# Another order at the boundary between two layers of a hybrid diffusion trunk

## The chip, the cores and the metric

The kernel runs on one core of a Trainium2 chip. The metric is the device time of one execution in microseconds (us), the median of several runs. Five engines work side by side, each through its own list of instructions in order: TensorE (PE, matrix products and transposes), VectorE (DVE), ScalarE (ACT), GpSimd (POOL) and SyncE (SP, which issues most of the transfers). They meet only through semaphores: an engine that reaches a wait stands still, and all that is listed behind the wait stands with it.

## The reference, cut to what matters

Two layers with separate weights run over 512 latent tokens and 128 context tokens of width 1024:

```python
h = rmsnorm(x, p['g_pre']) * (1.0 + scale) + shift
proj = h @ p['w_in']          # columns for mixers A, B, C, D
...
# A: gated delta rule in both directions, 4 heads of 128
qkv = silu(dwconv(pa[..., :3 * BR_W], conv_w))
g_all = -exp(a_log) * softplus(ab[:, 0] + dt_bias)     # decays
beta_all = sigmoid(ab[:, 1])
...
y = sum(gates * br, axis=2) @ p['w_out']
x = x + gate * rmsnorm(y, p['g_post'])
```

At the boundary, the end of layer one (y, its norm, the new x) meets the start of layer two (the norm of the new x, h, and the first columns of h @ w_in, which are mixer A's).

## The kernel before

All 640 tokens stay on the core, as five tiles of 128; tile 4 is the context. A product with fp32 accuracy is made of three passes over operands split in a high and a low part (h_hi, h_lo, w_hi, w_lo): high by high, high by low and low by high. A weight block of 128 columns comes by SP into a ring of two buffers (raw), ACT copies its high part (`split_hi`, L1544), DVE subtracts for the low part (`split_lo`, L2119), and PE multiplies it with h in 48 products of 320 tokens, into one of two PSUM buffers (psum_a). `project` (L747) can give such a block in pieces; `eighths` (L911) issues the pieces of a stretch of blocks. Helpers record most instructions, so L731 and L734 are all matmuls and transposes of PE, L1542 all of ACT's copies, and L2096 all of DVE's tensor-tensor work.

The order of each engine is written out by hand. At the end of layer one PE makes y in quarters of 256 columns per tile (`out_quarter`). For each tile ACT squares y (`y_squares`), DVE scales it (`y_gated`), POOL raises the mean square to the power -1/2, DVE adds (`x_added`), ACT squares the new x (`x_squares`), DVE takes the mean (`x_mean`), POOL the power again, and DVE normalizes (`x_normed`). PE then transposes the tile into PSUM (`turn_tile`, L1472), ACT applies scale and shift as eight activations of 128x128 (`modulated_tile`, L2032), and DVE makes h_hi and h_lo of it (`tile_split`, L2817), which signals `h_ready`. Tiles 0 to 2 hold more than the first 320 tokens, so PE multiplies the first two weight blocks of layer two with the first half of the tokens (`half_block(n, 0)`, L800) while tiles 3 and 4 are still on their way, and the gate columns too (`ab_half`). When all five tiles are there it does the second half.

Layer two's delta head starts with two strands. One is the gates: `ab_half`'s sums go through DVE (`ab_row`), five small products on PE (the fold, signal `ab_t`), DVE (`ab_v` 1), Exp and Ln on ACT (`ab_l`), DVE (`ab_v` 2), five more on PE (`gc_mm`), DVE (`ab_v` 3), three Exps on ACT (`gc_e`), DVE (`ab_done`). The other is the first head's q, k and v, weight blocks 0, 1 and 2: ACT takes a block from PSUM into a padded row (`A_take`), DVE convolves it (`A_convolve`, three instructions), ACT applies SiLU (`A_silu`), PE transposes it (`A_front`, L924), ACT copies the transposed tiles out (`A_front`, L1645). There is one padded row, so `A_take(0, 1)` waits for the first convolution. SiLU, Exp and Ln need different function tables on ACT, which an ACT_TABLE_LOAD puts in place.

Of the kernel before, what the change touches and what calls it, by code (L numbers as in the profile page):

```python
# [44 lines left out]
def program(nc, I, O):  # L45
# [3 lines left out]
    with ctx:  # L49
# [675 lines left out]
        def _(pe):  # L725
# [4 lines left out]
            def mm(out, l, r, start=True, stop=True):  # L730
                return T.matmul(out, l, r, start=start, stop=stop)  # L731
# [34 lines left out]
            for layer in range(DEPTH):  # L766
# [32 lines left out]

                def half_block(n, x):  # L800

                    of = slice(HALF * x, HALF * x + HALF)
                    out = psum_a[n % 2][:, 512 * x:512 * x + HALF]
                    pe.wait_ge(hi_ready.sem, hi_ready.at(1, n + 1))
                    for k in range(KT):
                        mm(out, w_hi[:, n, k, :], h_hi_v[:, k, of], k == 0, False)
                        mm(out, w_hi[:, n, k, :], h_lo_v[:, k, of], False, False)
                    pe.wait_ge(lo_ready.sem, lo_ready.at(1, n + 1))
                    for k in range(KT):
                        last = mm(out, w_lo[:, n, k, :], h_hi_v[:, k, of], False, k == KT - 1)  # L810
                    return last
# [71 lines left out]
                else:  # L883
                    pe.wait_ge(h_ready.sem, h_ready.at(1, TILES))
                    half_block(0, 1).then_inc(block_done.sem, block_done.step)
                    ab_half(1, 1).then_inc(ab_mm.sem, ab_mm.step)
                pe.wait_ge(ab_row.sem, ab_row.at(layer, 1))
                for t in range(TILES):
                    last = mm(M[:, AB_AT + 16 * t:AB_AT + 16 * t + 16], tmp640[0:32, 128 * t:128 * t + 128], fold_16[:, :])
                last.then_inc(ab_t.sem, ab_t.step)  # L890
                if layer:
                    half_block(1, 1).then_inc(block_done.sem, block_done.step)
                else:
                    piece(1)
                    piece(2)
                    piece(3)
                pe.wait_ge(ab_v.sem, ab_v.at(layer, 2))
# [200 lines left out]

                unit(0, 0, 2)
                for u in range(3):  # L1100
# [413 lines left out]
                out_quarter(3, 3).then_inc(out_second.sem, out_second.step)  # L1514
                out_quarter(2, 4).then_inc(block_done.sem, 2 * block_done.step)
                if layer == 0:
                    turn_tile(2)
                out_quarter(3, 4).then_inc(out_second.sem, out_second.step)
                if layer == 0:
                    pe.wait_ge(y_taken.sem, y_taken.at(0, 4))  # L1520
                    pe.wait_ge(h_ready.sem, h_ready.at(1, 3))
                    half_block(0, 0)
                    turn_tile(3)
                    half_block(1, 0)
                    turn_tile(4)
                    pe.wait_ge(ab_split.sem, ab_split.at(1, 1))
                    pe.wait_ge(ht_raw.sem, ht_raw.at(1, 4))
                    ab_half(1, 0)
# [3 lines left out]
        def _(act):  # L1532
# [21 lines left out]
            for layer in range(DEPTH):  # L1554
# [157 lines left out]
                if layer == 0:  # L1712
                    lam_exp(0)
                act.wait_ge(ab_v.sem, ab_v.at(layer, 1))
                A.activation(ab(9), ab(7), ACT.Exp, scale=-1.0)
# [3 lines left out]
                A.activation(ab(8), ab(8), ACT.Ln, bias=1.0).then_inc(ab_l.sem, ab_l.step)  # L1719
                A_take(0, 1)  # L1720
                act.wait_ge(ab_v.sem, ab_v.at(layer, 3))
                A.activation(ab(2), ab(8), ACT.Exp)
                A.activation(ab(3), ab(3), ACT.Exp)
                A.activation(ab(4), ab(7), ACT.Exp).then_inc(gc_e.sem, gc_e.step)
                A_hi(3)
                A_silu(0, 0, 2)
                A_take(0, 2)
# [304 lines left out]
                def modulated_tile(t):  # L2032
# [3 lines left out]
                    A.drain()  # L2036
                    for k in range(KT):
                        at = 1024 * (t % 2) + 128 * k
# [17 lines left out]
                else:  # L2056
# [7 lines left out]
                    modulated_tile(1)  # L2064
                    y_squares(3)
                    split_hi(1, 0, 0)
                    modulated_tile(2)
                    x_squares(3)
# [8 lines left out]
        def _(dve):  # L2077
# [68 lines left out]
            for layer in range(DEPTH):  # L2146
# [225 lines left out]
                V.tensor_copy(halves(tmp640[0:32, :]), banks(M, 1024)[0:32]).then_inc(ab_row.sem, ab_row.step)  # L2372
                A_lo(2)
                dve.wait_ge(ab_t.sem, ab_t.at(layer, 1))
                src = M[:, AB_AT:AB_AT + 80].rearrange("p (t d k h) -> p k d h t", t=5, d=2, k=2)
# [20 lines left out]
                tt(ab(3), ab(7), ab(8), ALU.subtract).then_inc(ab_v.sem, ab_v.step)  # L2396
                A_convolve(0, 1)
                dve.wait_ge(gc_e.sem, gc_e.at(layer, 1))
# [418 lines left out]
                def tile_split(t):  # L2817
# [5 lines left out]
                    tt(lo, f, hi.bitcast(f32), ALU.subtract).then_inc(h_ready.sem, h_ready.step)  # L2823

                out_lo(2)
                out_lo(3)
# [22 lines left out]
                else:  # L2849
# [16 lines left out]
                    tile_split(2)  # L2866
                    split_lo(1, 0, 0)
                    x_mean(3)
                    y_gated(4)
                    x_normed(3)  # L2870
                    x_added(4)
                    split_lo(1, 1, 1)
                    x_mean(4)
                    tile_split(3)
                    x_normed(4)
                    tile_split(4)
# [127 lines left out]
```

## Time and profile before

| | us |
|---|---|
| median of 3 runs | 2548.55 |
| the runs | 2547.03 to 2548.59 |
| the profiled execution, its own time | 2547.58 |
| span of its profile, first to last instruction | 2546.0 |
| TensorE's granted clock, mean over the span | 0.993 |

The profile is of one execution. A clock of 1.00 is the full 2.4 GHz, 0.5 is 1.2 GHz; a window's value is the mean over it. In the timelines a bracket tells how long the engine was idle before the instruction and what ended that; a pipelined matmul's length is longer than its distance from the next. Times there are from the start of the span. Layer two begins at about 1300.

### The profile page before, as it was taken

The page shows a single profiled execution, that of the slowest core. Times are in us where ns is not written, and L with a number is a line of the kernel's source. Part 1 is how long each engine was busy: PE and PEld are TensorE (multiplying, and loading weights), DVE is VectorE, ACT ScalarE, POOL GpSimd, SP SyncE. Part 2 cuts the span into 40 slices and gives each one's busy share as a digit, 9 for nine tenths or more (in the row PEclk, how much of TensorE's full clock was granted, in tenths as well). Part 3 has the DMA queues.
Part 4 walks back from the last instruction along what each step waited for, and adds up shares of the span by engine and source line. Part 5 has one row for each costly group of instructions (what it writes and reads, how often), then busy time and mean ns, then how long its engine had stood idle before and what let it go on. Part 6 is the DMA issues. An engine that isn't in the chain of part 4 may idle for free. (4 is left out here: it accounts for less than half of the span.)

```text
span 2546.0 us, 56136 instructions
## 1 busy us (share of the span) xinstructions
PE 2450.6 (96%) x23072; PEld 2336.7 (92%) x23072; DVE 1340.0 (53%) x2343; ACT 990.6 (39%) x1909; POOL 321.6 (13%) x398
## 2 busy tenths in 40 slices
PE   6999899999999999999989998999999999999998
PEld 5889889999999999989978887899999999999898
DVE  5566652677433434663555666427773343356644
ACT  4555532333234424542355455323332443254422
POOL 1322210000011101110003222100000010012000
PEclk9999999999999999999989999999999999999999
DMA  7111013111234323214221110231113333222122
GB/s 268 45 31 39 31 50 134 42 43 51 101 110 101 87 100 98 65 55 146 92 75 37 39 36 26 75 117 34 51 51 93 86 83 86 79 69 77 54 105 84
DMA packets 55734, 193.86 MB, mean 76 GB/s; under 512 B 9080, under 2 KB 9246, under 8 KB 55376
## 3 DMA queue, kind: packets, MB, share of 16 engines
q1 hardware_dynamic: 40352, 147.34, 17.3%
q0 software_dynamic: 15152, 43.24, 6.3%
q8 instruction: 170, 2.79, 0.5%
q14 instruction: 60, 0.49, 0.1%
HBM read 177.97 MB, written 8.39 MB: 73 GB/s over the span
## 5 line engine op out<-in xcount | busy, mean ns | idle before, releaser
L731 PE MATMUL proj<-h_hi,w_hi 128*128 128x320 f32 x3072 | 740.6, 321 | 7.4 <-DVE h_lo L2096 3.9
L731 PE MATMUL proj<-h_lo,w_hi 128*128 128x320 f32 x3072 | 705.2, 310 | 0.0
L731 PE MATMUL proj<-h_hi,w_lo 128*128 128x320 f32 x3072 | 699.4, 310 | 1.1 <-issue 1.1
L2096 DVE TENSOR_TENSOR w_lo<-raw,w_hi 128x1024 fp32r<-128x1024 f32 x232 | 288.9, 1246 | 521.0 <-ACT w_hi L1542 520.8
L731 PEld LDWEIGHTS proj<-h_hi,w_hi 128*128 128x128 f32 x3072 | 507.0, 189 | 22.4 <-issue 8.0
L731 PEld LDWEIGHTS proj<-h_lo,w_hi 128*128 128x128 f32 x3072 | 517.3, 189 | 0.0
L731 PEld LDWEIGHTS proj<-h_hi,w_lo 128*128 128x128 f32 x3072 | 514.2, 188 | 1.3 <-issue 1.3
L731 PE MATMUL mix<-area 64*64 64x64 f32 (+6 forms) x8176 | 472.2, 237 | 25.7 <-DVE area L2313 12.1
L731 PEld LDWEIGHTS mix<-area 64*64 64x64 f32 (+4 forms) x8176 | 406.5, 140 | 75.0 <-issue 33.9
L1542 ACT ACTIVATE w_hi<-raw 128x1024 fp32r<-128x1024 f32 x232 | 245.8, 1060 | 584.7 <-PE proj L731 382.1
L1542 ACT ACTIVATE area<-mix 128x256 f32<-128x256 f32 (+8 forms) x462 | 189.3, 433 | 626.9 <-PE mix L731 505.1
L2096 DVE TENSOR_TENSOR area<-area 128x512 f32<-128x512 f32 (+6 forms) x236 | 161.7, 717 | 37.3 <-ACT merged L2018 16.8
L494 POOL TENSOR_TENSOR stat<-stat,neg_half 128x5 f32<-128x5 f32 (+2 forms) x40 | 50.6, 1265 | 772.2 <-DVE stat L2274 330.3
L734 PE MATMUL mix<-ident,area 128*128 128x128 f32 x748 | 118.4, 277 | 10.9 <-DVE area L2096 3.6
L1542 ACT ACTIVATE area<-proj 128x128 f32<-128x128 f32 (+8 forms) x248 | 80.7, 391 | 123.5 <-PE proj L731 114.2
L731 PE MATMUL mix<-y_hi,w_hi 128*128 128x320 f32 x512 | 120.7, 317 | 3.0 <-DVE merged L2096 1.7
L731 PE MATMUL mix<-y_hi,w_lo 128*128 128x320 f32 x512 | 116.6, 309 | 0.0
L731 PE MATMUL mix<-y_lo,w_hi 128*128 128x320 f32 x512 | 116.6, 309 | 0.0
L734 PEld LDWEIGHTS mix<-ident,area 128*128 128x128 f32 x748 | 87.0, 141 | 23.0 <-ACT area L1542 8.7
L731 PEld LDWEIGHTS mix<-y_hi,w_hi 128*128 128x128 f32 x512 | 84.1, 188 | 8.1 <-issue 5.2
L2096 DVE TENSOR_TENSOR area<-area,mix 128x384 f32<-128x384 f32 (+3 forms) x112 | 46.7, 456 | 77.2 <-ACT area L1542 77.2
L731 PEld LDWEIGHTS mix<-y_hi,w_lo 128*128 128x128 f32 x512 | 85.6, 188 | 0.0
(299 smaller groups left out, 2659.0 us busy)
## 6 DMA issues: line engine op xcount, KB each, us to landing
raw<-in_w_in SPq DMA_DIRECT2D x128, 512.0 KB, 3.5
raw<-in_w_mb SPq DMA_DIRECT2D x96, 512.0 KB, 3.5
raw<-in_w_mod POOLq DMA_DIRECT2D x32, 512.0 KB, 4.7
area<-in_bias POOLq DMA_DIRECT2D x64, 128.0 KB, 4.6
raw<-in_w_out SPq DMA_DIRECT2D x16, 512.0 KB, 3.5
out_x<-area SPq DMA_DIRECT2D x10, 512.0 KB, 2.6
merged<-in_w_mod SPq DMA_DIRECT2D x8, 512.0 KB, 11.5
area<-area POOLq DMA_DIRECT2D x64, 64.0 KB, 2.0
```

The source lines that it names most:

```text
L494: P.tensor_tensor(stat[:, at:at + cols], stat[:, at:at + cols], neg_half[:, 0:cols], ALU.pow).then_inc(done_sig.sem, done_sig.step)
L731: return T.matmul(out, l, r, start=start, stop=stop)
L734: return T.transpose(out, src, ident[:, :])
L1542: return A.activation(out, x, ACT.Copy, scale=scale)
L2096: return V.tensor_tensor(out, a_, b_, op)
```

## The change

On PE, `turn_tile(2)` goes ahead of `out_quarter(2, 4)`, and `turn_tile(4)` goes between the high and the low pass of `half_block(1, 0)`. In layer two `half_block(1, 1)` goes ahead of the wait for `ab_row`, and block 2 is given in eight pieces: one ahead of the fold, six between the fold and the gate products, one behind these. On ACT, layer two's `A_take(0, 1)` goes ahead of the gates' first Exp, and the copy of block 3 and the SiLU of blocks 0 and 1 go ahead of the three decay Exps; tile 2's modulation goes ahead of the first weight copy. On DVE, layer two's `A_convolve(0, 1)` goes ahead of the fold's result, the last tiles' steps are listed in another order, and half of tile 4's modulation moves from ACT to DVE, as four new instructions (`modulated_half`). No arithmetic is added or dropped.

```diff
--- before.py
+++ after.py
@@ -797,7 +797,7 @@
                         last = mm(M[0:32, at:at + HALF], ab_both[:, k, :], h_lo_v[:, k, of], False, k == KT - 1)
                     return last
 
-                def half_block(n, x):
+                def half_block(n, x, before_lo=None):
 
                     of = slice(HALF * x, HALF * x + HALF)
                     out = psum_a[n % 2][:, 512 * x:512 * x + HALF]
@@ -805,6 +805,8 @@
                     for k in range(KT):
                         mm(out, w_hi[:, n, k, :], h_hi_v[:, k, of], k == 0, False)
                         mm(out, w_hi[:, n, k, :], h_lo_v[:, k, of], False, False)
+                    if before_lo:
+                        before_lo()
                     pe.wait_ge(lo_ready.sem, lo_ready.at(1, n + 1))
                     for k in range(KT):
                         last = mm(out, w_lo[:, n, k, :], h_hi_v[:, k, of], False, k == KT - 1)
@@ -884,16 +886,15 @@
                     pe.wait_ge(h_ready.sem, h_ready.at(1, TILES))
                     half_block(0, 1).then_inc(block_done.sem, block_done.step)
                     ab_half(1, 1).then_inc(ab_mm.sem, ab_mm.step)
+                    half_block(1, 1).then_inc(block_done.sem, block_done.step)
+                    piece = project(1, 2, 2, 2, 2, KT)
+                    piece(0)
                 pe.wait_ge(ab_row.sem, ab_row.at(layer, 1))
                 for t in range(TILES):
                     last = mm(M[:, AB_AT + 16 * t:AB_AT + 16 * t + 16], tmp640[0:32, 128 * t:128 * t + 128], fold_16[:, :])
                 last.then_inc(ab_t.sem, ab_t.step)
-                if layer:
-                    half_block(1, 1).then_inc(block_done.sem, block_done.step)
-                else:
-                    piece(1)
-                    piece(2)
-                    piece(3)
+                for i in range(1, 7 if layer else 4):
+                    piece(i)
                 pe.wait_ge(ab_v.sem, ab_v.at(layer, 2))
                 g = ab_s[:, 0:40]
                 for d in range(2):
@@ -1096,7 +1097,10 @@
                         last = mm(at(1792, d), decTs[par][:, d, t, :], vn[:, d, :])
                     last.then_inc(A_oa.sem, A_oa.step)
 
-                unit(0, 0, 2)
+                if layer:
+                    piece(7)
+                else:
+                    unit(0, 0, 2)
                 for u in range(3):
                     A_front(0, u)
                 eighths(0, 3, 0, 2)
@@ -1512,17 +1516,16 @@
                 if layer == 0:
                     turn_tile(1)
                 out_quarter(3, 3).then_inc(out_second.sem, out_second.step)
-                out_quarter(2, 4).then_inc(block_done.sem, 2 * block_done.step)
                 if layer == 0:
                     turn_tile(2)
+                out_quarter(2, 4).then_inc(block_done.sem, 2 * block_done.step)
                 out_quarter(3, 4).then_inc(out_second.sem, out_second.step)
                 if layer == 0:
                     pe.wait_ge(y_taken.sem, y_taken.at(0, 4))
                     pe.wait_ge(h_ready.sem, h_ready.at(1, 3))
                     half_block(0, 0)
                     turn_tile(3)
-                    half_block(1, 0)
-                    turn_tile(4)
+                    half_block(1, 0, lambda: turn_tile(4))
                     pe.wait_ge(ab_split.sem, ab_split.at(1, 1))
                     pe.wait_ge(ht_raw.sem, ht_raw.at(1, 4))
                     ab_half(1, 0)
@@ -1711,19 +1714,26 @@
                 A_hi(2)
                 if layer == 0:
                     lam_exp(0)
+                else:
+                    A_take(0, 1)
                 act.wait_ge(ab_v.sem, ab_v.at(layer, 1))
                 A.activation(ab(9), ab(7), ACT.Exp, scale=-1.0)
                 A.activation(exp_alog[:, :], vecs[:, layer, V_ALOG:V_ALOG + 8], ACT.Exp)
                 A.activation(ab(8), ab(8), ACT.Exp, scale=-1.0)
                 A.drain()
                 A.activation(ab(8), ab(8), ACT.Ln, bias=1.0).then_inc(ab_l.sem, ab_l.step)
-                A_take(0, 1)
+                if layer:
+                    A_hi(3)
+                    A_silu(0, 0, 2)
+                else:
+                    A_take(0, 1)
                 act.wait_ge(ab_v.sem, ab_v.at(layer, 3))
                 A.activation(ab(2), ab(8), ACT.Exp)
                 A.activation(ab(3), ab(3), ACT.Exp)
                 A.activation(ab(4), ab(7), ACT.Exp).then_inc(gc_e.sem, gc_e.step)
-                A_hi(3)
-                A_silu(0, 0, 2)
+                if layer == 0:
+                    A_hi(3)
+                    A_silu(0, 0, 2)
                 A_take(0, 2)
                 for u in range(3):
                     A_front(0, u)
@@ -2034,7 +2044,7 @@
                     act.wait_ge(mod_ready.sem, mod_ready.at(1, KT))
                     act.wait_ge(xt_mm.sem, xt_mm.at(1, t + 1))
                     A.drain()
-                    for k in range(KT):
+                    for k in range(KT // 2 if t == 4 else KT):
                         at = 1024 * (t % 2) + 128 * k
                         last = A.activation(tile_f32[:, t, 128 * k:128 * k + 128], M[:, at:at + 128], ACT.Identity,
                                             scale=g_scale[:, k, g:g + 1], bias=mods[:, 1, k, g:g + 1])
@@ -2063,8 +2073,8 @@
                     x_squares(2)
                     modulated_tile(1)
                     y_squares(3)
+                    modulated_tile(2)
                     split_hi(1, 0, 0)
-                    modulated_tile(2)
                     x_squares(3)
                     y_squares(4)
                     split_hi(1, 1, 1)
@@ -2371,6 +2381,8 @@
                 fence()
                 V.tensor_copy(halves(tmp640[0:32, :]), banks(M, 1024)[0:32]).then_inc(ab_row.sem, ab_row.step)
                 A_lo(2)
+                if layer:
+                    A_convolve(0, 1)
                 dve.wait_ge(ab_t.sem, ab_t.at(layer, 1))
                 src = M[:, AB_AT:AB_AT + 80].rearrange("p (t d k h) -> p k d h t", t=5, d=2, k=2)
                 for d in range(2):
@@ -2394,7 +2406,8 @@
                 V.tensor_scalar(ab(AB_NEG_MID), M[:, GC_AT + 104:GC_AT + 144], -1.0, None, ALU.mult)
                 fence()
                 tt(ab(3), ab(7), ab(8), ALU.subtract).then_inc(ab_v.sem, ab_v.step)
-                A_convolve(0, 1)
+                if layer == 0:
+                    A_convolve(0, 1)
                 dve.wait_ge(gc_e.sem, gc_e.at(layer, 1))
                 mul(ab(5), ab(1), ab(2)).then_inc(ab_done.sem, ab_done.step)
                 A_lo(3)
@@ -2822,6 +2835,13 @@
                     fence()
                     tt(lo, f, hi.bitcast(f32), ALU.subtract).then_inc(h_ready.sem, h_ready.step)
 
+                def modulated_half(t):
+                    dve.wait_ge(xt_mm.sem, xt_mm.at(1, t + 1))
+                    for k in range(KT // 2, KT):
+                        at = 1024 * (t % 2) + 128 * k
+                        V.tensor_scalar(tile_f32[:, t, 128 * k:128 * k + 128], M[:, at:at + 128], g_scale[:, k, 1:2], mods[:, 1, k, 1:2], ALU.mult, ALU.add)
+                    fence()
+
                 out_lo(2)
                 out_lo(3)
                 if layer == 0:
@@ -2864,15 +2884,16 @@
                     tile_split(1)
                     x_added(3)
                     tile_split(2)
-                    split_lo(1, 0, 0)
                     x_mean(3)
                     y_gated(4)
+                    split_lo(1, 0, 0)
+                    x_added(4)
                     x_normed(3)
-                    x_added(4)
+                    x_mean(4)
+                    x_normed(4)
                     split_lo(1, 1, 1)
-                    x_mean(4)
                     tile_split(3)
-                    x_normed(4)
+                    modulated_half(4)
                     tile_split(4)
 
 
```

## Rows read from the trace of the kernel before

**Rows 1.** The page, busy time of each engine and its share of the span.

```profile
PE 2450.6 (96%) x23072; PEld 2336.7 (92%) x23072; DVE 1340.0 (53%) x2343; ACT 990.6 (39%) x1909; POOL 321.6 (13%) x398
```

**Rows 2.** Windows of the layer boundary: us, PE, PEld, DVE, ACT, POOL busy, clock, DMA share, GB/s.

```profile
1231.50:1236.50 5.00, 4.95 (x27) 4.83 (x28) 2.27 (x2) 0.20 (x1) 0.00 (x0) 0.66 0.54 153
...
1272.60:1286.90 14.30, 14.29 (x122) 14.08 (x120) 9.33 (x13) 11.80 (x31) 2.26 (x4) 1.00 0.13 54
...
1289.40:1299.10 9.70, 9.68 (x56) 9.43 (x56) 5.55 (x9) 4.71 (x11) 1.92 (x3) 0.82 0.45 160
...
1301.40:1304.80 3.40, 3.40 (x24) 2.53 (x24) 0.00 (x0) 2.19 (x7) 0.00 (x0) 1.00 0.00 0
...
1307.60:1315.30 7.70, 7.66 (x40) 6.74 (x40) 1.34 (x2) 1.77 (x4) 1.68 (x3) 0.78 0.40 138
...
1317.70:1325.60 7.90, 7.90 (x34) 7.86 (x35) 2.44 (x10) 1.98 (x5) 0.00 (x0) 0.57 0.25 67
```

**Rows 3.** PE in order of time: start us, length us, what; idle time before, releaser.

```profile
1231.55 0.39 PE L731 MATMUL proj<-w_hi,h_hi 128*128 128x256 f32 x1 [1.73 <-DVE h_lo L2096]
...
1295.34 0.39 PE L731 MATMUL proj<-h_hi,w_hi 128*128 128x320 f32 x1
...
1301.37 1.09 PE L734 MATMUL mix<-ident,area 128*128 128x128 f32 x8 [2.27 <-DVE area L2815]
...
1307.60 0.60 PE L731 MATMUL proj<-h_hi,w_hi 128*128 128x320 f32 x1 [2.79 <-DVE h_lo L2096]
...
1317.67 2.13 PE L731 MATMUL mix<-fold,tmp 32*128 32x16 f32 x10 [2.41 <-DVE tmp L2372]
...
1335.32 0.44 PE L734 MATMUL mix<-ident,area 128*128 128x128 f32 x2 [0.54 <-ACT area L1542]
...
1339.99 0.38 PE L734 MATMUL mix<-ident,ab_s 128*128 128x128 f32 x2
```

**Rows 4.** ACT in order of time, same columns.

```profile
1284.39 2.91 ACT L2039 ACTIVATE merged<-mix,mod,g_scale 128x128 f32<-128x128 f32 x8
...
1293.65 1.06 ACT L2029 ACTIVATE merged<-area 128x1024 f32<-128x1024 f32 x1 [3.60 <-DVE area L2805]
...
1313.01 0.83 ACT L1542 ACTIVATE area<-proj 128x320 f32<-128x320 f32 x3 [7.49 <-issue]
...
1327.94 0.24 ACT L1722 ACTIVATE ab_s<-ab_s 128x40 f32<-128x40 f32 x1
...
1330.13 1.28 ACT L1638 ACT_TABLE_LOAD   x1 [0.74 <-DVE area L2252]
...
1331.42 1.28 ACT L1638 ACTIVATE area<-area 128x1282 f32<-128x1282 f32 x1
...
1337.32 0.74 ACT L1638 ACTIVATE area<-area 128x641 f32<-128x641 f32 x1 [0.20 <-DVE area L2252]
...
1337.99 1.15 ACT L1652 ACTIVATE area<-mix,ab_s 128x128 f32<-128x128 f32 x4
```

**Rows 5.** DVE in order of time, same columns.

```profile
1279.57 0.76 DVE L2815 TENSOR_SCALAR area<-area,stat 128x1024 f32<-128x1024 f32 x1 [0.76 <-POOL stat L494]
...
1284.31 1.29 DVE L2805 SCALAR_TENSOR_TENSOR area<-area,stat 128x1024 f32<-128x1024 f32 x1
...
1305.55 0.69 DVE L2821 CAST h_hi<-merged 128x1024 fp32r<-128x1024 f32 x1 [4.23 <-ACT merged L2039]
...
1306.32 1.22 DVE L2096 TENSOR_TENSOR h_lo<-merged,h_hi 128x1024 fp32r<-128x1024 f32 x1
...
1322.66 0.20 DVE L2382 SCALAR_TENSOR_TENSOR ab_s<-ab_s 128x40 f32<-128x40 f32 x1 [2.11 <-ACT ab_s L1719]
...
1327.55 0.55 DVE L2248 TENSOR_SCALAR area<-area,small 128x641 f32<-128x641 f32 x1
...
1329.16 0.89 DVE L2252 SCALAR_TENSOR_TENSOR area<-area,small 128x641 f32<-128x641 f32 x1
```

**Rows 6.** Groups of one shape on DVE: busy us, mean ns, idle before.

```profile
L2719 DVE TENSOR_SCALAR area<-mix,stat 128x128 f32<-128x128 f32 x40 | 14.0, 350 | 41.9 <-PE mix L731 41.8
```

## The prediction

> **What bounds the kernel now.** I read the page first: TensorE (PE) is busy 96% of the span [rows 1], so only an edit that takes time out of PE's own row of work can pay; a wait removed from ScalarE (ACT) or VectorE (DVE) pays as far as PE was held by it. Then I read the windows of the layer boundary [rows 2]: from 1272.6 to 1286.9 PE has no gap, and from there to 1325.6 it is either paused or, in three stages, granted less than the full clock. The PE timeline names the pauses [rows 3]: 2.5 us between 1286.9 and 1289.4, then 2.27, 2.79 and 2.41, each ended by DVE, and 0.54 ended by ACT: 10.5 us. The low clock comes on top: 9.7 us at 0.82, 7.7 at 0.78 and 7.9 at 0.57 [rows 2] would at full clock be 1.75, 1.7 and 3.4 us shorter, 6.85 together. So some 17 us lie in the boundary for an order that keeps PE fed. ACT and DVE timelines [rows 4, 5] then tell what each pause waited for: a chain of transposition (PE), modulation (ACT) and split (DVE) for tile after tile, then in layer two the delta head's gate chain.
>
> The sum is made against the profiled execution's own time, 2547.58 us (span 2546.0 and 1.58 around it); that is 1.0 below the median of the runs, 2548.55, and inside them.
>
> **Part one, up to the last tile (h_ready).** Only order changes, but for modulated_half.
> Tile 2's transposition moves ahead of out_quarter(2, 4). It needs x_normed(2), which ends at 1280.33 [rows 5]; eight transposes take 1.0 [rows 3], so ACT can modulate tile 2 from 1281.5 to 1284.4 (2.91, [rows 4]) where it began at 1284.39. ACT's first weight copy goes behind that; its cover is that half_block(0, 0) waits for tile 2 anyway. The quarters displaced end some 0.3 later, about 1287.1. DVE is now late: x_added(3) ends at 1285.6, so tile_split(2), 0.69 + 1.22 and hops [rows 5], ends at 1287.6 where PE got it for 1289.4. That pause falls from 2.5 to 0.5.
> half_block(0, 0) takes 3.6 at full clock (24 products from 1295.34 to 1299.1, [rows 2, 3]): its first part runs to 1290.0. Behind tile_split(2) DVE does x_mean(3), y_gated(4), about 1.2 together with the wait for ACT's last squares, then split_lo(1, 0, 0), the size of h_lo's 1.22 [rows 5]: 1290.0, just in time. half_block ends at 1291.2; x_added(4), 1.29, at 1291.3, x_normed(3), 0.76, at 1292.05. PE waits 0.8 for it, transposes tile 3 to 1292.9 and starts half_block(1, 0). Meanwhile x_squares(4), 1.06 and its read [rows 4], is done at 1292.7, POOL's power costs DVE 0.76 [rows 5], x_normed(4) ends at 1294.4 and the second split_lo at 1295.6. Tile 4's transposition, now inside half_block(1, 0), starts at 1295.2 without a wait; the half block ends at 1297.2 and ab_half(1, 0), 2.4 (1302.22 on), at 1299.6.
> ACT modulates tile 3 till 1296.1; DVE splits it till 1298.1. Half of tile 4's modulation stays on ACT (1.45, half of 2.91), half goes to DVE. The trace has no such DVE instruction. Lower bound: half of x_normed's 0.76, so 0.4 for the four; upper bound: four of the same-shaped TENSOR_SCALAR from PSUM at 0.35 [rows 6], 1.4. I take 1.1, near the latter, which also reads PSUM. Then tile_split(4): 1301.2. Before, h_ready came for PE at 1307.60. **Gain so far 6.4**, with a PE pause of 1.5 in place of 2.27 + 2.79.
>
> **Part two, from h_ready = 0.** PE: half_block(0, 1) to 3.6, ab_half to 6.0, half_block(1, 1) moved here, to 9.6. ACT's take, 0.83 [rows 4], ends at 4.7; before, the fold began 3.83 after that take ended [rows 3, 4], so ab_row stands at 8.5 and DVE's A_lo(2), 1.2, at 9.7. piece(0), an eighth of a block that is two half blocks long, 0.9, runs 9.7 to 10.6; the fold, 2.13 in a stage at 0.57 [rows 3, 2], is 1.2 at full clock: 11.8; pieces 1 to 6, 5.3: 17.1.
> The gate chain now stands behind A_take(0, 1) on ACT and A_convolve(0, 1) on DVE, which wait for half_block(1, 1): take to 10.6, convolution 2.5 (three instructions, 1327.55 to 1330.05, [rows 5]) to 13.1. The sums behind the fold took 0.75 (fold's end 1319.80; DVE idle 2.11 up to 1322.66), ACT's part 2.1 [rows 3, 5], the next short DVE group about 0.8: ab_v(2) at 16.8. The pieces cover it by 0.3; without them it would be a pause of 5. The gate products with DVE's group behind them took 1.95 (1325.60, the end of the last window, to the convolution at 1327.55, [rows 2, 5]), of which I give PE 1.1 and DVE 0.8: PE to 18.2, piece(7) to 19.1, ab_v(3) at 19.0.
> ACT after its Ln at 16.0: weight copy 1.06 (the size of x_squares), table load 1.28 and SiLU 1.28 [rows 4], 19.6. PE waits 0.5 there and makes two of the three transpositions, to 20.6. ACT then loads a table and does the three decay Exps, 0.24 each and overlapping [rows 4]: 21.4; A_take(0, 2): 22.2; first front copy, about 0.6: 22.8. PE's third transposition waits for that copy: **a new pause of 2.2**. The eighths of block 3 start at 23.0, which is 1324.2; before, they started 0.2 behind the transposition at 1335.32 [rows 3]: PE has gained 11.3.
> ACT pays one more table load: SiLU, Exp, SiLU where SiLU stayed loaded. A_lo(3) and the third convolution end at 25.3, load and SiLU (1.28 + 0.74) at 27.4 = 1328.6, before 1338.06; A_front(3), 1.15, at 1329.75, before 1339.14 [rows 4]. PE asks for it with its transposition at 1339.99 [rows 3], 0.85 of slack, so PE keeps 10.2 of its 11.3. Everything behind (kqn, masks, levels) hangs on these two engines and moves with them; SP's loads for blocks 2 to 5 and POOL's pad and state load have releasers that all come earlier, so no queue is entered later.
> **Sum: 6.4 + 4.9 - 1.1 = 10.2 us; 2547.58 - 10.2 = 2537.4**, on the median's footing 2538.3. I forecast 2537.9.
>
> A table load here is 1.28 us with the next ACTIVATE 0.01 behind it [rows 4]. The Trainium skill, ScalarE: Activation LUTs, What ACT_TABLE_LOAD costs, gives the same load plus a drain of about 1.38, 2.66 for each switch, and speaks against any order that alternates table sets, as this one does. By it the extra switch would cost 1.4 more and 8.8 would be the sum; the row, which shows no such gap, decides.
>
> **Clock.** A pause of 1.73 was followed by a stage at 0.66, those of 2.41 and 2.79 by 0.57 and 0.78, but the one of 2.27 by none [rows 2, 3]. The new pauses of 1.5 and 2.2 are in that band. A fall costs up to 1.75 (above). After the 2.2 one, 0.9 of that goes into PE's wait for A_front(3); after the 1.5 one it is paid in full, since half_block(0, 1) heads the chain. I count neither in the sum and both in the range.
>
> **Rivals.**
> 1. The clock falls after both pauses: 1.75 + 0.85 less, 2540.0. For: the 1.73 row; against: the 2.27 row.
> 2. Part two gives nothing (4.9 - 1.1 = 3.8 lost) because ACT becomes the bound there: 2541.2. Its chain from the Ln to the first front copy holds loads for SiLU and Exp, with a third ahead of the second SiLU; at twice the 1.28 each they add 3.84. For: every one of them is now on PE's path; against: in [rows 4] the SiLU starts 1.29 after its load does, so nothing more than the load is paid. The page named above is on this rival's side.
> 3. The boundary gains but what follows does not move: the levels of head 0 are set by something with a clock of its own, and 0 to 5 come out, 2543 to 2548. For: the levels have PE waits on DVE; against: all their releasers move too.
> 4. Slower. The pause before the third transposition sits in a row of short PE work, and the clock stays low from h_ready on, through half blocks, pieces and eighths. PE has some 20 us of work from there to A_front(5); at half clock throughout it takes 20 more and 2557 comes out. The gain is gone once the low stretch passes 20 us (half of that lost). Against: the longest here is under 8 us [rows 2].
>
> **Numbers.** Forecast 0.66; rival 1 0.13, rival 2 0.10, rival 3 0.08, rival 4 0.03. No change is taken as within 0.2%, 5.1 us, about what a measurement of this kernel can tell. The forecast and rivals 1 and 2 are beyond it: faster 0.89; rival 3 is the same, 0.08; slower 0.03. Range: up to rival 2 with 1.0 for the median's footing, 2542.5; down by 0.7 for a cheap modulated_half, 1 for the new pauses being shorter than worked out and 1.75 for a fall elsewhere that goes away, 2534.5.
>
> **What the changed profile would show.** Right: h_ready reached by PE near 1301.2; no pause over 1.6 us before it; the fold after one piece; no PE wait at the gate products; 1.5 to 2.5 us at the third transposition; five table loads from the Ln to the Exp of the first head's decay masks, where there were four. Wrong: DVE's four modulations over 1.4; ab_v(2) later than the pieces; a low clock over more than 3.5 us; PE waits growing in the levels.

## The result, and the profile after

The changed kernel takes 2536.26 us, median of ten runs (2534.2 to 2539.08); the kernel before 2545.0 (ten runs, 2540.57 to 2548.59). The ratio is 0.9967 with an interval of 0.9959 to 0.9975: 8.4 us faster, between 6.4 and 10.4 (the medians alone differ by 8.7). The forecast was 2537.9, and 10.2 us of gain.

The spans of the two profiles, 2546.0 and 2533.9, differ by 12.1, and part of that is chance. PE in time order shows where the change begins, at the transposition of tile 1, which no edit touches. Kernel before:

```profile
1276.37 1.03 PE L734 MATMUL mix<-ident,area 128*128 128x128 f32 x8
```

PE of the changed kernel (columns as in [rows 3]):

```profile
1272.88 1.04 PE L734 MATMUL mix<-ident,area 128*128 128x128 f32 x8
...
1284.10 0.38 PE L731 MATMUL proj<-h_hi,w_hi 128*128 128x320 f32 x1 [0.38 <-issue]
...
1288.48 1.09 PE L734 MATMUL mix<-ident,area 128*128 128x128 f32 x8 [0.61 <-DVE area L2828]
...
1298.05 0.41 PE L731 MATMUL proj<-h_hi,w_hi 128*128 128x320 f32 x1 [1.76 <-DVE h_lo L2106]
...
1310.04 0.28 PE L731 MATMUL mix<-fold,tmp 32*128 32x16 f32 x1
...
1316.63 0.29 PE L731 MATMUL mix<-ab_s,tri 128*128 128x20 f32 x2
...
1319.00 0.30 PE L734 MATMUL mix<-ident,area 128*128 128x128 f32 x1 [0.22 <-ACT area L1641]
...
1321.90 0.44 PE L734 MATMUL mix<-ident,area 128*128 128x128 f32 x2 [1.84 <-ACT area L1545]
```

So 3.49 of the 12.1 is there before the changed code starts. From that transposition, the last tile (the first product of half_block(0, 1)) comes after 31.23 before (1307.60 [rows 3]) and 25.17 now: 6.06 gained. From the last tile to the eighths of block 3, which start 0.2 behind the third transposition (the last row), it was 27.9 and is 24.07. The fold, the gate products and the first products of the levels' opening run without a pause; two pauses of any size are left, 1.76 and 1.84.

The windows of the changed kernel, columns as in [rows 2]; the last row runs from the last tile to the first 64x64 product of the levels:

```profile
1298.05:1303.23 5.18, 5.18 (x25) 5.14 (x26) 0.00 (x0) 0.00 (x0) 1.68 (x3) 0.67 0.57 193
1303.23:1316.63 13.40, 13.40 (x93) 12.61 (x92) 7.89 (x17) 5.89 (x14) 0.00 (x0) 1.00 0.13 45
1316.63:1322.10 5.47, 3.41 (x28) 2.94 (x27) 2.13 (x8) 5.43 (x11) 0.00 (x0) 1.00 0.00 0
1322.10:1326.50 4.40, 4.40 (x22) 4.36 (x21) 4.15 (x5) 4.04 (x7) 0.00 (x0) 0.61 0.36 123
...
1298.05:1345.59 47.54, 44.85 (x286) 42.55 (x286) 22.04 (x38) 27.90 (x54) 13.05 (x11) 0.93 0.21 70
```

and the same last stretch of the kernel before:

```profile
1307.60:1357.42 49.82, 46.24 (x285) 44.06 (x286) 23.09 (x38) 26.68 (x53) 13.04 (x11) 0.90 0.21 67
```

Both remaining pauses are followed by PE work at a low clock, 0.67 and 0.61. Part two has gained 2.28 up to the levels, not 3.8. The sum from the transposition to the levels, 6.06 + 2.28 = 8.3, is the gain that the span has still at its end: 12.1 - 3.5 = 8.6.

ACT of the changed kernel ([rows 4]) from the last tile of the boundary to the second SiLU:

```profile
1292.94 1.51 ACT L2049 ACTIVATE merged<-mix,mod,g_scale 128x128 f32<-128x128 f32 x4 [0.32 <-PE mix L734]
...
1315.22 1.04 ACT L1545 ACTIVATE w_hi<-raw 128x1024 fp32r<-128x1024 f32 x1
1316.28 1.28 ACT L1641 ACT_TABLE_LOAD   x1
1317.57 1.28 ACT L1641 ACTIVATE area<-area 128x1282 f32<-128x1282 f32 x1
1318.87 1.28 ACT L1731 ACT_TABLE_LOAD   x1
1320.16 0.24 ACT L1731 ACTIVATE ab_s<-ab_s 128x40 f32<-128x40 f32 x1
...
1320.56 0.80 ACT L1545 ACTIVATE area<-proj 128x320 f32<-128x320 f32 x3
1321.24 1.52 ACT L1545 ACTIVATE area<-mix 128x512 f32<-128x512 f32 x3
...
1323.72 1.28 ACT L1641 ACT_TABLE_LOAD   x1
1325.02 0.74 ACT L1641 ACTIVATE area<-area 128x641 f32<-128x641 f32 x1
```

SiLU, Exp, SiLU: three loads of 1.28, each followed by its ACTIVATE 0.01 or 0.02 later. DVE ([rows 5]) with its half of tile 4 and the gate sums:

```profile
1293.42 1.23 DVE L2106 TENSOR_TENSOR h_lo<-merged,h_hi 128x1024 fp32r<-128x1024 f32 x1
1294.56 1.36 DVE L2842 TENSOR_SCALAR merged<-mix,g_scale,mod 128x128 f32<-128x128 f32 x4
1296.00 0.69 DVE L2834 CAST h_hi<-merged 128x1024 fp32r<-128x1024 f32 x1
...
1315.34 0.20 DVE L2394 SCALAR_TENSOR_TENSOR ab_s<-ab_s 128x40 f32<-128x40 f32 x1 [2.12 <-ACT ab_s L1724]
...
1316.03 0.14 DVE L2398 SCALAR_TENSOR_TENSOR ab_s<-ab_s,exp_alog 128x40 f32<-128x40 f32 x1
```

ab_v(2) is up at 1316.17 and PE takes it at 1316.63, directly behind its pieces: 0.46 to spare, where 0.3 was worked out (PE was itself held up here by the stage at 0.67).

Theory after this result: the order of the tiles gives about 6; the new opening of layer two gives nothing by its order, and gains at most what low clock it avoids. Rivals: the opening's order itself is worth the 3.8 forecast and one disturbance hid it; or ACT's half tile on DVE or the SiLU taken ahead is what pays.

### The profile page after: what moved, and what is told of

Its sections match the earlier page's. It is cut to its first block and busy times, and to the rows that moved or that the text cites. A ratio compares the mean times of both kernels' runs of the same rounds, so it can differ in the third digit from the quotient of the medians.

```text
span 2533.9 us, 56139 instructions
## 1 busy us (share of the span) xinstructions
PE 2446.3 (97%) x23072; PEld 2332.0 (92%) x23072; DVE 1340.2 (53%) x2347; ACT 989.5 (39%) x1906; POOL 321.1 (13%) x398
## 5 line engine op out<-in xcount | busy, mean ns | idle before, releaser
L731 PE MATMUL mix<-area 64*64 64x64 f32 (+6 forms) x8176 | 473.3, 237 | 25.0 <-DVE area L2323 12.1
L734 PE MATMUL mix<-ident,area 128*128 128x128 f32 x748 | 118.7, 278 | 11.3 <-ACT area L1545 4.4
L734 PEld LDWEIGHTS mix<-ident,area 128*128 128x128 f32 x748 | 87.2, 141 | 23.9 <-ACT area L1545 10.4
L731 PEld LDWEIGHTS mix<-y_lo,w_hi 128*128 128x128 f32 x512 | 85.6, 188 | 0.0
## 6 DMA issues: line engine op xcount, KB each, us to landing
merged<-in_w_mod SPq DMA_DIRECT2D x8, 512.0 KB, 11.4
```

The lines of the kernel that those rows point to most:

```text
L734: return T.transpose(out, src, ident[:, :])
```

## The experiments

Each was timed in five rounds against the kernel before in the same batch. "Full clock" below is an account over the runs of a kernel: mean span times its mean granted clock, and the rest of the span as the share lost to the clock. The clock has three digits and the runs scatter: a difference of two kernels is good to about 1 us at full clock, and to about 2 in the share lost.

**The tiles alone** (all of the diff up to h_ready, layer two's opening as before).

```diff
-                    half_block(1, 0)
-                    turn_tile(4)
+                    half_block(1, 0, lambda: turn_tile(4))
...
+                    modulated_half(4)
```

> Only the tile part of the change: the moved transpositions, the order of the last tiles' steps on ACT and DVE, the four modulations on DVE; layer two's opening as before. If the two parts add, as the forecast has it, TensorE gets the last tile about 6 us earlier than before (3.5 us of the changed profile's lead are there before the change begins), the fold again waits some 2.4 us, and the kernel is 6 us under the kernel before. If the tile part only pays because the new opening can use the early tile, less than 3 us is left; if the opening gave nothing, all of the 8.7 us is here.

Measured: 2537.06 (11 runs), ratio 0.9976 (0.9967 to 0.9985), 6.1 us less, between 3.8 and 8.4. Windows and PE:

```profile
1300.11:1346.50 46.39, 43.16 (x285) 40.99 (x286) 23.07 (x38) 26.69 (x53) 13.06 (x11) 0.96 0.21 72
```

```profile
1300.11 0.41 PE L731 MATMUL proj<-h_hi,w_hi 128*128 128x320 f32 x1 [1.76 <-DVE h_lo L2097]
...
1308.30 0.28 PE L731 MATMUL mix<-fold,tmp 32*128 32x16 f32 x1 [2.06 <-DVE tmp L2373]
```

The last tile is 25.17 behind tile 1's transposition, as with the whole change. The old opening behind it takes 46.39 to the levels here, with 2.06 of pause at the fold, and 49.82 before: the same instructions, 3.4 apart, of which 0.35 is a shorter pause at the fold and the rest the clock.

**The opening alone** (only layer two's hunks, tiles as before).

```diff
+                    half_block(1, 1).then_inc(block_done.sem, block_done.step)
+                    piece = project(1, 2, 2, 2, 2, KT)
+                    piece(0)
...
+                    A_hi(3)
+                    A_silu(0, 0, 2)
```

> Only layer two's opening: block 1's second half and block 2 around the fold, the second convolution ahead of the gates, SiLU ahead of the decay exponentials; the tiles as before. If the parts add: 2.5 to 4 us under the kernel before, no wait at the fold or at the gate products, a new wait of about 2 us at the third transposition. If ACT's extra table load takes back what the fold's wait gave: within 1 us of the kernel before.

Measured: 2542.2 (11 runs), ratio 0.9996 (0.9987 to 1.0005): 1.0 us less, between 3.3 less and 1.3 more. Windows and PE:

```profile
1304.96:1350.00 45.04, 42.23 (x286) 39.44 (x286) 23.28 (x38) 27.56 (x54) 13.06 (x11) 1.00 0.23 74
```

```profile
1304.96 0.42 PE L731 MATMUL proj<-h_hi,w_hi 128*128 128x320 f32 x1 [2.21 <-DVE h_lo L2105]
...
1327.55 0.44 PE L734 MATMUL mix<-ident,area 128*128 128x128 f32 x2 [1.83 <-ACT area L1544]
...
1332.50 0.43 PE L734 MATMUL mix<-ident,ab_s 128*128 128x128 f32 x2
```

This stretch ran wholly at the full clock, and the opening takes 45.04 in it, with the eighths at 22.8. Over the runs the span at full clock is 2527.4, and 2527.5 before: the order gives nothing that these runs can tell. The runs lose 13.9 to the clock and those of before 15.4, a difference within their scatter. Its 11 runs go from 2538.17 at a mean clock of 0.997 to 2547.87 at 0.991.

**The old opening without pauses** (the tiles alone, and products that nobody reads put into the pauses ahead of ab_half(1, 0) and behind ab_half(1, 1)).

```diff
+                    for k in range(5):
+                        mm(M[0:32, 1024:1024 + HALF], ab_both[:, k, :], h_hi_v[:, k, 0:HALF], k == 0, False)
+                        mm(M[0:32, 1024:1024 + HALF], ab_both[:, k, :], h_lo_v[:, k, 0:HALF], False, k == 4)
                     ab_half(1, 0)
...
                     ab_half(1, 1).then_inc(ab_mm.sem, ab_mm.step)
+                    for k in range(7):
+                        mm(M[0:32, 0:HALF], ab_both[:, k, :], h_hi_v[:, k, 0:HALF], k == 0, False)
+                        mm(M[0:32, 0:HALF], ab_both[:, k, :], h_lo_v[:, k, 0:HALF], False, k == 6)
```

> The tile part alone, with the old opening, and products whose result nobody reads in two pauses: ten ahead of the gate columns' first half, fourteen behind their second half, where TensorE stood idle 2.06 us for the fold. Theory (the new opening gives nothing but the low clock that it avoids: both openings take 45 us from the last tile to the first level at full clock): no low stretch from the last tile to the first levels, 44.5 to 45 us between them, and the time is that of the changed kernel or up to 1.5 better, 8 to 10 under the kernel before. Rival (the order gains by itself, as the forecast's sum has it, 3 to 4 us): no more than 1.5 faster than the tile part alone, and still 2 us behind the changed kernel.

Measured: 2535.81 (6 runs), ratio 0.9962 (0.995 to 0.9974), 9.7 us less. Windows, then PE:

```profile
1300.45:1345.59 45.14, 43.92 (x300) 40.96 (x300) 23.10 (x38) 26.66 (x53) 13.06 (x11) 1.00 0.23 74
```

```profile
1323.49 0.44 PE L734 MATMUL mix<-ident,area 128*128 128x128 f32 x2 [0.54 <-ACT area L1549]
```

At the full clock the old opening takes 45.14 to the levels (45 at most was expected) and 23.2 to the eighths, and the new one, in the run of the opening alone, 45.04 and 22.8. This kernel is as fast as the changed kernel, with none of part two.

**Products in the pauses, nothing else** (the kernel before, with 16 and 14 such products).

```diff
+                    for k in range(8):
...
                     ab_half(1, 0)
...
                     ab_half(1, 1).then_inc(ab_mm.sem, ab_mm.step)
+                    for k in range(7):
...
```

> The kernel before, in its own order, with products whose result nobody reads in the last two pauses of the boundary: sixteen (2.35 us) ahead of the gate columns' first half, where TensorE stood idle 2.79 us, and fourteen behind their second half, where it stood idle 2.41 us for the fold. Nothing is ordered anew. Theory (the old opening's length was the low clock): from the last tile to the first level 45 to 45.5 us instead of 49.8, and the kernel is 2 to 4.5 us under the kernel before. Rival (the order was what it cost): no change, or slower by the products that do not fit, under 1 us.

Measured: 2542.7 (11 runs), before 2546.65 (15 runs), ratio 0.9984 (0.9975 to 0.9993): 4.1 us less, 1.8 to 6.4. Windows and PE:

```profile
1310.21:1355.70 45.49, 43.93 (x300) 40.96 (x300) 23.08 (x38) 26.66 (x53) 13.05 (x11) 1.00 0.21 73
```

```profile
1310.21 0.41 PE L731 MATMUL proj<-h_hi,w_hi 128*128 128x320 f32 x1 [0.46 <-DVE h_lo L2102]
...
1318.75 0.28 PE L731 MATMUL mix<-fold,tmp 32*128 32x16 f32 x1 [0.36 <-DVE tmp L2378]
```

No instruction of the kernel moves, the last tile comes at the same 31.22 and the levels follow after 45.49 and not 49.82. At full clock the runs stand at 2528.4, those of before in this batch at 2527.9; the clock takes 12.5 and 16.5: what is gained is clock. That is as much as part two was forecast to give, without any reordering.

**SiLU behind the decays** (the changed kernel with layer two's SiLU back behind the three Exps).

```diff
-                    A_silu(0, 0, 2)
...
-                    A_silu(0, 0, 2)
+                A_silu(0, 0, 2)
```

> The changed kernel with one edit undone: SiLU of blocks 0 and 1 behind the decay exponentials again (block 3's copy stays ahead). By the forecast's sums TensorE waits at the first transposition instead of the third, until about 23.4 us after the last tile where it was 19.6, but the second SiLU then needs no table load: the kernel is 0 to 1.5 us slower than the changed one, so 7 to 9 us under the kernel before. Rival: SiLU ahead is what carries the opening, and without it 3 to 4 us of the gain are lost. Other rival: the extra table load costs more than the order gives, and this kernel is 1 us or more faster than the changed one.

Measured: 2538.95 (11 runs), ratio 0.9976 (0.9967 to 0.9985): 2.3 us less gain than the changed kernel, where 0 to 1.5 was expected; the two intervals overlap, so that it is more than 1.5 is not shown. PE, then a window:

```profile
1302.17 0.41 PE L731 MATMUL proj<-h_hi,w_hi 128*128 128x320 f32 x1 [1.75 <-DVE h_lo L2105]
...
1324.50 1.11 PE L734 MATMUL mix<-ident,area 128*128 128x128 f32 x8 [3.13 <-ACT area L1641]
...
1325.82 0.69 PE L734 MATMUL mix<-ident,area 128*128 128x128 f32 x2 [0.21 <-ACT area L1545]
```

```profile
1302.17:1307.30 5.13, 5.12 (x35) 4.72 (x36) 0.39 (x1) 1.25 (x4) 1.69 (x3) 1.00 0.58 188
```

The window is of the last tile's stage: the full clock behind a pause of 1.75. Taking the SiLU ahead turns one pause of 3.13 into one of 1.84 and one of 0.22. At full clock the runs stand at 2524.1, and the changed kernel's at 2523.8; the clock takes 12.9 and 11.2. By this account the larger pause, too, costs mostly through the clock, but 1.7 is no more than the scatter.

**Tile 4 whole on ACT** (no half on DVE).

```diff
-                    for k in range(KT // 2 if t == 4 else KT):
+                    for k in range(KT):
...
-                    modulated_half(4)
```

> The changed kernel with all eight modulations of tile 4 on ACT. The changed profile has ACT done with its half 1.5 us before DVE is done with its own (1294.45 against 1295.92), and ACT could have done the other half by 1295.9: then the last tile comes within 0.2 us of where it came, and the time is that of the changed kernel. Rival, the forecast's assumption that the halves run side by side and are worth the difference: the last tile comes 1 us or more later.

Measured: 2536.46 (6 runs), ratio 0.9968 (0.9956 to 0.998): 8.1 us less, the same as the change. ACT, then DVE:

```profile
1296.60 2.90 ACT L2049 ACTIVATE merged<-mix,mod,g_scale 128x128 f32<-128x128 f32 x8 [0.32 <-PE mix L734]
```

```profile
1299.53 0.69 DVE L2834 CAST h_hi<-merged 128x1024 fp32r<-128x1024 f32 x1 [1.22 <-ACT merged L2049]
```

DVE idles 1.22 where it did 1.36 of modulation. In the changed kernel ACT ends its half at 1294.45, when DVE is still at tile 3's split; its own half begins at 1294.56: DVE starts its half just as ACT would have gone on, so nothing runs in parallel that mattered. The pause ahead of the last tile is 1.62 instead of 1.76, and the tile comes after 25.03 instead of 25.17.

**The pause ahead of the last tile filled** (ten products ahead of ab_half(1, 0), on the changed kernel).

```diff
+                    for k in range(5):
+                        mm(M[0:32, 1024:1024 + HALF], ab_both[:, k, :], h_hi_v[:, k, 0:HALF], k == 0, False)
+                        mm(M[0:32, 1024:1024 + HALF], ab_both[:, k, :], h_lo_v[:, k, 0:HALF], False, k == 4)
```

> The changed kernel with ten products more on TensorE ahead of the gate columns' first half (their result is overwritten by the real ones), 1.5 us of work where it stood idle 1.76 us before the last tile. Theory (what is left to lose here is the low clock that follows the pause): the pause falls to 0.3, the last tile comes when it came, 25.2 us after tile 1's transposition, the half block behind it takes 3.6 us instead of 5.2, and the kernel is 1 to 1.5 us faster than the changed one, so 9.5 to 10 under the kernel before. Rival (the low clock comes whatever TensorE does): the same time as the changed kernel, or up to 1.5 slower.

Measured: 2536.34 (6 runs), ratio 0.9967 (0.9955 to 0.9979), 8.4 us less: no gain over the change, where 1 to 1.5 was expected, a miss. Windows and PE:

```profile
1300.33:1346.33 46.00, 43.30 (x286) 41.01 (x286) 22.07 (x38) 27.91 (x54) 13.06 (x11) 0.96 0.22 72
```

```profile
1300.33 0.42 PE L731 MATMUL proj<-h_hi,w_hi 128*128 128x320 f32 x1 [0.29 <-DVE h_lo L2109]
...
1322.64 0.44 PE L734 MATMUL mix<-ident,area 128*128 128x128 f32 x2 [1.84 <-ACT area L1548]
```

The pause is gone; the clock falls behind the other one, 1.84 (0.61 over the 4.4 us that follow), as it does in the changed kernel. Over the runs the clock takes 11.4, and 11.2 in the changed kernel.

**The changed kernel once more**, unedited, for that miss.

> The changed kernel once more, beside the filled kernel before on the same chip: 7 to 10 us under the kernel before, and 3 to 6 under the filled one.

Measured: 2536.16 (5 runs), ratio 0.9958 (0.9944 to 0.9972): 10.7 us under the kernel before and 6.5 under the filled one, each a little more than was expected. Windows:

```profile
1303.74:1308.90 5.16, 5.16 (x35) 4.75 (x36) 0.43 (x1) 1.29 (x4) 1.68 (x3) 1.00 0.59 191
...
1303.74:1349.73 45.99, 43.30 (x285) 40.99 (x286) 22.07 (x38) 27.90 (x54) 13.05 (x11) 0.96 0.22 73
```

The same pause of 1.75 is followed here by the full clock, where the first profile had 0.67, and the stretch is 1.55 shorter. Of the six profiles that have this pause at 1.6 to 1.8 (both of the changed kernel, the tiles alone, SiLU behind, the whole tile, the Exps later), only the first shows a fall behind it. It comes in some executions only, so that filling it saves little on the median.

**The decay Exps later** (the changed kernel; the three Exps and DVE's product behind the second SiLU and ACT's first two fronts of masks; PE's fourth front waits for ab_v(3) and no more for the product, and POOL waits for the product behind its copies).

```diff
                 for u in range(3, 5):
                     A_front(0, u)
+                if layer:
+                    decays()
                 for u in range(5, 8):
```

> The changed kernel with the decay exponentials behind the second SiLU and the first two decay masks: ACT takes block 2 and copies the first three transposed parts right after the first SiLU, DVE runs the third convolution ahead of the decays' product, TensorE waits for the third gate step instead of the decays' product ahead of the masks, GpSimd waits for it later. If the third transposition's wait of 1.84 us is due to the table load, the exponentials and block 2's take in front of its copy: that wait is under 0.7, one table load is gone, the second SiLU ends 2 to 3 us earlier, and the kernel is 2 to 3.5 us faster than the changed one, 10.5 to 12 under the kernel before. Rival (the wait only moves to the masks or the first head's norms): within 1 us of the changed kernel.

Measured: 2533.92 (5 runs), ratio 0.9958 (0.9946 to 0.9971), 10.7 us less. ACT, PE and windows:

```profile
1322.43 0.74 ACT L1644 ACTIVATE area<-area 128x641 f32<-128x641 f32 x1
...
1325.64 1.28 ACT L1729 ACT_TABLE_LOAD   x1
...
1328.01 1.27 ACT L1670 ACTIVATE area<-area 128x1280 f32<-128x1280 f32 x1
```

```profile
1320.49 0.44 PE L737 MATMUL mix<-ident,area 128*128 128x128 f32 x2 [0.25 <-ACT area L1548]
```

```profile
1299.76:1304.90 5.14, 5.14 (x35) 4.73 (x36) 0.40 (x1) 1.26 (x4) 1.69 (x3) 1.00 0.58 190
...
1299.76:1342.67 42.91, 41.81 (x286) 39.44 (x286) 22.96 (x38) 25.41 (x52) 13.06 (x11) 1.00 0.24 77
```

Two loads fewer (the second SiLU needs none, nor does the Exp of the decay masks, the last row of ACT; one fewer was expected), 0.25 in place of 1.84 at the third transposition, and 42.91 to the levels where the change's opening needs 45.04 at the same clock: this one is shorter by its order, by 2.1. Over the runs the span at full clock is 2521.3, against 2523.8. The first window shows the last tile's stage, behind a pause of 1.75, at the full clock.

**All together** (the changed kernel with the filled pause, the later Exps, and six of tile 4's eight modulations on ACT, two on DVE from another part of PSUM).

```diff
-                    for k in range(KT // 2 if t == 4 else KT):
+                    for k in range(6 if t == 4 else KT):
```

> The changed kernel with the ten products, with the exponentials later, and with six of tile 4's eight modulations on ACT and two on DVE (those two transposed into a free bank). By the sums the last tile comes 0.6 us earlier, the pauses of 1.76 and 1.84 are gone and with them the low stretches: 4 to 6 us faster than the changed kernel, 13 to 15 under the kernel before. If one pause only moves, 2 to 3 us less than that.

Measured: 2531.9 (6 runs), ratio 0.9951 (0.9939 to 0.9963): 12.5 us less than before, a little under what was expected, and 4 less than the changed kernel; of the kernels run, the fastest. Windows:

```profile
1299.95:1342.75 42.80, 41.70 (x287) 39.34 (x286) 22.96 (x38) 25.39 (x52) 13.06 (x11) 1.00 0.24 78
```

The six to two split puts the last tile at 24.69 instead of 25.17.

## Why the prediction was right, and where it was not

**Part one** held. The last tile comes 6.06 earlier (6.4 worked out), and the tiles alone give 6.1. The pauses are 0.38, 0.61 and 1.76 (0.5, 0.8 and 1.5), 2.75 in place of 7.6, so 4.8 of the 6.06 is pause. The rest goes with a clock that the sum did not name: its old side holds the 9.7 us at 0.82 [rows 2], its new side was worked out at full clock. From tile 1's transposition to the last tile the granted clock is 0.95 before (0.89 and 0.95 in the opening alone and in the kernel before with filled pauses), and 1.00 in every profile with the new order of the tiles. DVE's four modulations took 1.36, at the upper bound of 0.4 to 1.4 and not the 1.1 taken; that is about the 0.26 by which the last pause is longer. The half tile itself, a term of the sum, counts for nothing: ACT alone is as fast.

**The opening's times** came close one by one at the full clock, with the opening alone: the eighths of block 3 at 22.8 (23.0), no wait at the fold or at the gate products, 0.17 at the first transposition (0.5), 1.83 at the third (2.2), the second SiLU done 26.45 after the last tile (27.4; 27.7 in the first profile of the changed kernel, with its low clock), the predicted extra load of 1.28. The Trainium skill, ScalarE: Activation LUTs, What ACT_TABLE_LOAD costs, adds a drain of about 1.38 to each load; this trace shows no more than 0.02 on either side of a load, and 1.28 is the whole price. So rival 2's price did not come. Its outcome nearly did: part two gave next to nothing by its order, and the pause that took the gain back, 1.84, stands behind ACT's SiLU, load and Exps, as the run with the Exps later shows.

**The step that failed is the +4.9 of part two**: "eighths of block 3 start at 23.0 ... PE has gained 11.3". The 23.0 was built at the full clock; the 27.9 it was set against had two stages at 0.78 and 0.57 in it [rows 2], 1.7 and 3.4 too long by the prediction's own account. At the same clock the old opening, its pause at the fold filled, is 23.2 to the eighths and 45.14 to the levels (45.49 with the old order of the tiles), the new one 22.8 and 45.04: of the 4.9 the order is 0.4, and what PE keeps of it at the levels, forecast as 3.8, is 0.1 to 0.5. The term of -1.1 for PE's wait for A_front(3) came to 0.3: from the third transposition to the third group of the masks' transpositions it is 4.67 before [rows 3] and 4.95 with the opening alone. The new order exchanges 2.06 to 2.41 at the fold and 0.54 at the transposition for 0.22 and 1.84: one pause for another. What it could save is low clock, and that the prediction had left out of the sum by its own words, while it counted it in through the 27.9.

**The clock**, on the other side, was left out for the new pauses. Rival 1 had 2.6 for a fall behind both; the first profile had both, and 47.54 against 45.04 is 2.5, while the repeated run had only the second. The prediction's sign of being wrong, "a low clock over more than 3.5 us", came with them: 5.18 at 0.67 and 4.40 at 0.61. It also misread its rows twice here: a fall costs more than "up to 1.75", as the stage at 0.57 cost 3.4, and a pause of 1.5 lies below its band, which begins at 1.73. (The range's upper end, 2541.2 and 1.0, is 2542.2 and not 2542.5.) Of what the gain is made in the runs: against the 28 runs of the kernel before that were timed with the tiles alone, the mean span falls by 8.0, 3.7 of it at full clock (2527.5 to 2523.8) and 4.3 less lost to the clock (15.4 to 11.2). The tiles alone have 4.8 and 1.6 of the two, the opening alone 0.1 and 1.6. So the tiles' order is a gain at full clock, mostly in pauses. That the opening gains in clock fits the profiles but is not shown: alone it may have gained nothing. That the whole has 1.1 less at full clock than the tiles alone is at the edge of the scatter and not settled.

**The number** was 1.6 above the measured time while the gain was 1.8 too large, since the kernel before takes 2545.0 over ten runs and not the 2548.55 of the first three: the two misses partly cancel, and that is luck. So is what the first profile shows of part two: 2.28 of the 3.8, by clock and hardly by order. Rivals 3 and 4 did not happen: what is won at the boundary, 8.3, is there at the end of the span.

## What to carry to other kernels

Set a stage against another only at the same granted clock: an old stage at 0.57 and a new one worked out at full clock make an order look better than it is, and every new pause needs the same account. An order that exchanges one pause for another of its size gave nothing here but a chance at the clock; look for the instruction that makes the wait (here a table load and three Exps that could go behind the second SiLU, 2 us) before putting more work ahead of it. Where pauses can't be removed, products that nobody reads, put into them, are a cheap test of what the clock takes.

## What the runs showed of the hardware

One and the same pause is or isn't followed by the 1.2 GHz level: 1.76 ahead of the last tile by 0.67 in one execution, 1.75 or 1.76 by 1.00 in four others (the repeated run, the tiles alone, the SiLU behind, the Exps later). Ahead of the third transposition 1.84 was followed by 0.61 or 0.62 over some 4.4 us in four profiles (the changed kernel twice, the whole tile, the filled pause); with the opening alone, pauses of 2.21 and 1.83 were followed by none. So the length of a pause alone did not decide it here, and what did is open. One profile can't tell what an order costs by the clock; the scatter of one kernel's runs does (2538 to 2548 us at 0.997 to 0.991 for the opening alone). Keeping PE busy through two pauses with products without use gave 4.1 us to the kernel before.
